# The DRAM round trip of the hidden chunks issued from SyncE's queue instead of ScalarE's

### What does this kernel compute?

```python
def swiglu(h, w_gate, w_up, w_down):
    return (jax.nn.silu(h @ w_gate) * (h @ w_up)) @ w_down

for i in range(DEPTH):
    ...
    f = swiglu(rms_norm(x, norm_gains[i, 2]), ffn_w_gate[i], ffn_w_up[i], ffn_w_down[i])
    x = x + rms_norm(f, norm_gains[i, 3])
```

### What was edited?

The two helpers that issue the store and the reads move from ScalarE's program to SyncE's. In SyncE's queue they stand between the loads: the store of a chunk after the first load of a pass, its reads after the second. The first two passes of loads are unrolled, without store and reads, the loop has eight passes, and the last chunk's store and reads follow the loop, ahead of the last load. In VectorE's loop the rest of the pass's first unit is made ahead of the hidden product and the block transposition instead of behind them.

```diff
--- before.py
+++ after.py
@@ -631,13 +631,32 @@
                     v = w_raw[:, u % RING, :].rearrange("p (t n) -> p t n", t=2)
                     load(u, more, v[:, 0:1, :], down[:, bass.ds(t, 1), :], v[:, 1:2, :], down[:, bass.ds(t + 1, 1), :])
 
+                def hidden_out(c, more=0):
+                    sp.wait_ge(hid_turned, BY_DMA * li + c + more)
+                    sp.dma_start(hid_way[:, :], hid_blocks).then_inc(hid_out, 16)
+
+                def hidden_in(c, more=0):
+                    sp.wait_ge(hid_out, 16 * (BY_DMA * li + c) + more * 16)
+                    for b in range(4):
+                        rows = slice(32 * b, 32 * b + 32)
+                        sp.dma_start(hid_there[rows, :].rearrange("p (a e) -> p a e", a=4),
+                                     hid_way[:, P * b:P * b + P].rearrange("(a i) e -> i a e", a=4)).then_inc(hid_in, 16)
+
                 load_gu(u, 0, 0, 0)
                 load_gu(u + 1, 0, 4, 0)
-                with sp.Fori(0, NCH - 1) as i:
-                    load_gu(u + 2, i * 3, 0, (i + 1) * FCH)
-                    load_gu(u + 3, i * 3, 4, (i + 1) * FCH)
-                    load_down(u + 4, i * 3, i * 2)
+                for i in range(2):
+                    load_gu(u + 2 + 3 * i, 0, 0, (i + 1) * FCH)
+                    load_gu(u + 3 + 3 * i, 0, 4, (i + 1) * FCH)
+                    load_down(u + 4 + 3 * i, 0, 2 * i)
+                with sp.Fori(0, NCH - 3) as i:
+                    load_gu(u + 8, i * 3, 0, (i + 3) * FCH)
+                    hidden_out(1, i)
+                    load_gu(u + 9, i * 3, 4, (i + 3) * FCH)
+                    hidden_in(1, i)
+                    load_down(u + 10, i * 3, i * 2 + 4)
                 u += 2 + 3 * (NCH - 1)
+                hidden_out(BY_DMA)
+                hidden_in(BY_DMA)
                 load_down(u, 0, 2 * (NCH - 1))
                 u += 1
             chunks = col_units(3072)
@@ -1133,17 +1152,6 @@
                     act.wait_ge(hid_in, 64 * (BY_DMA * n["ffn"] + c) + more * 64)
                     act.activation(in_order(ht_head), arrived, ACT.Copy).then_inc(hidt_head, 1)
 
-                def hidden_out(c, more=0):
-                    act.wait_ge(hid_turned, BY_DMA * n["ffn"] + c + more)
-                    act.dma_start(hid_way[:, :], hid_blocks).then_inc(hid_out, 16)
-
-                def hidden_in(c, more=0):
-                    act.wait_ge(hid_out, 16 * (BY_DMA * n["ffn"] + c) + more * 16)
-                    for b in range(4):
-                        rows = slice(32 * b, 32 * b + 32)
-                        act.dma_start(hid_there[rows, :].rearrange("p (a e) -> p a e", a=4),
-                                      hid_way[:, P * b:P * b + P].rearrange("(a i) e -> i a e", a=4)).then_inc(hid_in, 16)
-
                 head(u + RING)
                 act.wait_ge(rstd_done, n["rstd"])
                 silu(u + 2)
@@ -1151,18 +1159,14 @@
                 hidt_first()
                 silu(u + 4, bank=4)
                 head(u + 2 + RING)
-                hidden_out(1)
                 head(u + 3 + RING)
-                hidden_in(1)
                 head(u + 4 + RING)
                 hidt(1, u + 4)
                 with act.Fori(0, NCH - 3) as i:
                     head(u + 5 + RING, i)
                     silu(u + 7, i)
                     head(u + 6 + RING, i)
-                    hidden_out(2, i)
                     head(u + 7 + RING, i)
-                    hidden_in(2, i)
                     hidt(2, u + 7, i)
                 v = u + 3 * (NCH - 3)
                 head(v + 5 + RING)
@@ -1997,9 +2001,9 @@
                 if widen:
                     b_widened(0)
                 with dve.Fori(0, NCH - 3) as i:
+                    rest(u + 5 + RING, i)
                     hidden(2, i)
                     blocks_turned(2, i)
-                    rest(u + 5 + RING, i)
                     rest(u + 6 + RING, i)
                     rest(u + 7 + RING, i)
                     hidt(2, i)
```

### What does the profiler show before the change?

The page is one execution under the profiler, slowest core; times in us unless marked ns, Lnnn a source line. Parts: engine busy times, 40 slices in busy tenths (PEclk is TensorE's granted clock), DMA queues, the critical chain, the costliest instruction groups (busy, mean ns, idle before and its releaser), DMA issues.

```text
span 1376.4 us, 20363 instructions
## 1 busy us (share of the span) xinstructions
PE 1351.8 (98%) x6689; PEld 1101.7 (80%) x6689; DVE 1018.6 (74%) x1925; ACT 796.6 (58%) x1556; POOL 177.1 (13%) x323
## 2 busy tenths in 40 slices
PE   7999999999999999999999999999999999999998
PEld 6788888887887888879888888888888888777667
DVE  6978666669566666669766666699887777789976
ACT  6676654547665655448656554566665455575344
POOL 4100000000111000002000000001049992000000
PEclk9999999999999999999999999999999999999999
DMA  8534766675433767773326677744357666553132
GB/s 282 166 121 136 231 217 218 215 257 187 143 94 112 246 213 220 233 226 123 123 90 224 214 225 231 237 159 163 124 177 231 225 214 215 169 182 122 62 122 92
DMA packets 180308, 249.22 MB, mean 181 GB/s; under 512 B 10392, under 2 KB 124640, under 8 KB 180240
## 3 DMA queue, kind: packets, MB, share of 16 engines
q1 hardware_dynamic: 152352, 224.05, 50.2%
q10 hardware_dynamic: 25920, 18.89, 4.6%
q0 software_dynamic: 1968, 5.43, 1.4%
HBM read 237.84 MB, written 10.49 MB: 180 GB/s over the span
## 4 chain that ended last, share of the span: by engine, by line
PE 46%; DVE 6%; ACT 2%; issue 1%; DMA 0%; ACTq 0%; DVEq 0%
PE ps L2094 11%; PE ps L2096 11%; PE ps L2095 11%; PE ps L2100 2%; PE ps L2108 2%; PE ps L2104 2%; PE ps L2372 1%; DVE w_rest L1380 1%; ACT w_head L829 1%; PE ps L2431 1%; DVE w_rest L1378 1%; DVE x L1443 1%; PE ps L2360 1%; DMA k_t<-hid_way 0%; PE ps L2124 0%
## 5 line engine op out<-in xcount | busy, mean ns | idle before, releaser
L2094 PE MATMUL ps<-w_head,xt_head 128*128 128x512 f32 (+1 forms) x1200 | 467.0, 389 | 4.3 <-DVE w_rest L1380 2.3
L2096 PE MATMUL ps<-w_head,xt_rest 128*128 128x512 f32 (+1 forms) x1200 | 459.7, 383 | 0.0
L2095 PE MATMUL ps<-w_rest,xt_head 128*128 128x512 f32 (+1 forms) x1200 | 459.1, 383 | 0.0
L1380 DVE SCALAR_TENSOR_TENSOR w_rest<-w_raw,gain_t,w_head 128x512 fp32r<-128x512 f32 (+1 forms) x596 | 416.7, 764 | 5.7 <-ACT w_head L829 4.7
L829 ACT ACTIVATE w_head<-w_raw,gain_t 128x512 fp32r<-128x512 f32 (+1 forms) x596 | 375.1, 700 | 69.4 <-DMA w_raw<-in_ffn_w_up_dram 23.3
L2094 PEld LDWEIGHTS ps<-w_head,xt_head 128*128 128x128 f32 x1200 | 226.0, 188 | 51.3 <-issue 5.5
L2096 PEld LDWEIGHTS ps<-w_head,xt_rest 128*128 128x128 f32 x1200 | 225.8, 188 | 44.9
L2095 PEld LDWEIGHTS ps<-w_rest,xt_head 128*128 128x128 f32 x1200 | 226.2, 188 | 41.4
L829 ACT ACTIVATE w_head<-w_raw 128x1024 fp32r<-128x1024 f32 x124 | 124.7, 1053 | 81.5 <-PE ps L2096 75.9
L1378 DVE TENSOR_TENSOR w_rest<-w_raw,w_head 128x1024 fp32r<-128x1024 f32 x124 | 146.8, 1223 | 6.9 <-ACT w_head L829 6.4
L1970 DVE SCALAR_TENSOR_TENSOR hid<-ps,rstd_x,gate_s 128x256 f32<-128x256 f32 x88 | 38.6, 480 | 119.5 <-ACT gate_s L1124 119.5
(11 more groups left out here) (496 smaller groups left out, 1571.7 us busy)
## 6 DMA issues: line engine op xcount, KB each, us to landing
w_raw<-in_ffn_w_gate_dram SPq DMA_DIRECT2D x88, 512.0 KB, 4.3
w_raw<-in_ffn_w_up_dram SPq DMA_DIRECT2D x88, 512.0 KB, 5.8
w_raw<-in_ffn_w_down_dram SPq DMA_DIRECT2D x88, 512.0 KB, 6.2
w_raw<-in_a_w_in_dram SPq DMA_DIRECT2D x48, 512.0 KB, 4.8
w_raw<-in_b_w_in_dram SPq DMA_DIRECT2D x24, 512.0 KB, 4.8
w_raw<-in_w_in_dram SPq DMA_DIRECT2D x24, 512.0 KB, 4.7
hid_way<-q_t ACTq DMA_DIRECT2D x36, 256.0 KB, 2.0
k_t<-hid_way ACTq DMA_DIRECT2D x144, 64.0 KB, 5.0
```

What stands on the lines that cost most here:

```text
L1380: ins = dve.scalar_tensor_tensor(w_rest[:, s, w], raw(u)[:, w], by, hd, ALU.mult, ALU.subtract)
L2094: pe.matmul(out_, hd, wh, start=first, stop=False)
L2095: pe.matmul(out_, hd, wr, start=False, stop=False)
L2096: return pe.matmul(out_, rt, wh, start=False, stop=last)
```

### How fast was the old version?

| | |
|---|---|
| median of three runs | 1378.08 us (1377.48 to 1379.27) |
| profiled execution, its own time | 1378.08 us |
| span in the profile | 1376.4 us |
| TensorE (PE) busy | 1351.8 us, 98% |
| VectorE (DVE) busy | 1018.6 us, 74% |
| ScalarE (ACT) busy | 796.6 us, 58% |
| granted TensorE clock | 1.0 |
| DMA | 249.22 MB, mean 181 GB/s |

### Faster or slower?

The kernel now needs 2.6% more time.

The changed kernel takes 1413.82 us (1409.04 to 1419.41, four runs) against 1378.45 us for the kernel before on the same chip: ratio 1.0259, 95% interval 1.0217 to 1.0300, slower. The profiled execution took 1413.38 us; its span is 1411.7 us against 1376.4, and the mean granted clock of TensorE is 0.994 instead of 1.0.

What follows compares the result with a forecast made beforehand. The prediction took TensorE to bound the kernel and added 2 us for the four feed-forward stages: 1378.1 + 2, given as 1380.0 us, range 1376.0 to 1387.0, with chances of 0.12 faster, 0.46 same, 0.42 slower.

Steps and rivals of the forecast that it cites:

- TensorE bounds the stage: Feed-forward loops: TensorE's matmuls run without a gap, so a shorter chain wins at most about 3 us, 0.2% of the time.
- The first pass of each stage: Store behind a weight load: chunk ready at 171.8, 1.8 us late, or near 170, just in time; 0.5 us per stage, 2 us.
- In the later passes: Feed-forward passes after the first: VectorE's earlier subtraction lets the load ahead of the store leave earlier; the slack holds.
- The slack of one pass, 3.7 us: First pass of layer 0, kernel before: from the turned chunk's rest (165.55, taking 0.69) to TensorE's first product at 169.95.
- One microsecond lost in each of 36 passes: Feed-forward passes: the case of every pass losing 1 us, giving 1414 us, thought unlikely.

### Why was the prediction wrong?

The main cause of the slowdown is the place of the weight loads against the round trip of a hidden chunk through DRAM. The change lets a load of 1 MB go ahead of the store and another ahead of the reads. The first chunk of each stage that takes this way then comes too late. In the passes behind it the closed chain from one turned chunk to the next (next unit's head and rest, hidden product, transposition, store, reads, next chunk's head) takes longer than TensorE's pass, in layer 0 from 16.36 to 17.57 us against 16.32. With nothing else altered in the changed kernel but the whole round trip issued ahead of the three loads of a pass, it took 1374.9 us instead of 1413.8, and TensorE's waits for the chunk fell from 25.5 us to 0.3.

The steps of the prediction:

- *TensorE bounds the stage, and a shorter chain can win only about 3 us.* Right. With the round trip ahead of the loads the kernel was 4 us faster than before (ratio 0.9966, interval 0.9953 to 0.9979), at 1374.9 us; the prediction had named 1375.5 as what a chain without waits would give.
- *The first pass of each stage: the store leaves behind a load, and the chunk is 1.8 us late or just in time; 0.5 us for each of four stages, 2 us.* The mechanism was right and layer 0 close: the chunk was ready at 171.62 (forecast 171.8), and TensorE waited 1.30 us. The term was too small: the four first passes cost 1.30, 1.18, 2.22 and 6.20 us of waits, 10.9 us of the 25.5. The slack was read in layer 0 alone, and in layer 3, where the load ahead of the reads waited for slowed rests (below), the wait was 6.20 us. The sum of the prediction, 1378.1 + 2, is 1380.1 and not 1380.0, which changes nothing.
- *In the later passes the load ahead of the store leaves earlier, thanks to VectorE's earlier rest, and the slack holds.* This is the step that failed: it put the later passes at nothing, and they cost 14.6 us of waits. It held the earlier load for a help, and it is the harm: in the kernel before the load left 2.8 us behind the store, and now its bytes stand in front of the store's. VectorE's new order alone, with store and reads still in ScalarE's queue, cost 27.5 us (1406.5): the load starts ahead of the store (by 2.0 us in the third pass of layer 0), and the store's median landing went from 2.0 to 3.9 us. With that load held until the store had landed, the same order took 1382.9 us, and the store 2.0 again. So the load ahead of the store makes most of that cost; the order and the hold together leave 3.9 us over the kernel before.
- *The slack of one pass, 3.7 us, stands for the later ones, as if each pass were separate.* This was taken for granted. In the kernel before, the second pass of layer 0 had only 2.0 us, and the passes hang together: ScalarE makes a turned chunk's head ahead of the next unit's head, so a late chunk delays the next hidden product, and with it the next chunk. Whether lateness dies out or stays hangs on that loop against the pass: it was 0.33 us over in the second pass of layer 0, and over in each of the next five. With the next heads and rests made ahead of the chunk's, the kernel took 1395.9 us; the waits of the four first passes stayed (11.3 us) and those of the later passes fell from 14.6 us to 3.2. That edit also starts the load sooner, so its share is not separated.
- *No price was set on TensorE's clock.* A mean granted clock of 0.994 is about 8.5 us of the run (0.006 of 1411.7, an estimate). In the 5 us in which TensorE stood idle in layer 3 and the 5 after it, the granted clock was 0.75 and 0.56, and a product then took 0.63 us instead of 0.39.
- *One microsecond lost in each of 36 passes would make 1414 us, unlikely.* The time came out there (1413.8) by chance, as the loss was not so spread: 18 waits, half of their 25.5 us in four waits of layer 3, and the rest of the time in slower products behind them.

Why layer 3 lost most (17.0 of 34.8 us of longer stages): GpSimd works there on tables for the last block, and the rests of VectorE are slowed. A rest of a unit that takes 2.74 us in layer 0 took up to about twice that; on the timeline of the changed kernel in layer 3 (the second line is the hidden product that comes behind such a rest):

```profile
1091.98 5.60 DVE L1384 SCALAR_TENSOR_TENSOR w_rest<-w_raw,gain_t,w_head 128x512 fp32r<-128x512 f32 x4
1097.51 0.86 DVE L1974 SCALAR_TENSOR_TENSOR hid<-ps,rstd_x,gate_s 128x256 f32<-128x256 f32 x2
```

With the new order such a rest stands ahead of the hidden product, so the chain grows by it; and a late rest holds the load that stands ahead of the reads in SyncE's program (in the first pass of layer 3 the two loads were issued 6.28 us apart, at 1060.27 and 1066.55, in layer 0 2.64 us apart, and the reads behind them ended in TensorE's longest wait, 6.2 us). Slow rests alone do little harm. The kernel before had them too (two units' rests in 10.6 to 11.1 us instead of 5.35) and took 153.9 us for the stage. With the new order and the load held behind the store some took 3.6 to 6.1 us, and the stage 155.0; with the round trip ahead of the loads some took 3.4 to 4.6, and the stage 152.7. The Trainium skill says on the page "SBUF — State Buffer", section "SBUF: two separate sides", that VectorE and GpSimd share a port pair as an exclusive lock, which also holds for a VectorE operation with two SBUF inputs against a GpSimd operation that reads SBUF. The rests have such inputs, and 5.60 us beside a busy GpSimd agrees with it, but no run here shows that it is that port.

The rival was that the move to the shared queue is the cause by itself. It fell in its simple form. VectorE's new order alone costs 27.5 us without the move. Putting only the store ahead of the load in the changed kernel (store 2.1 us again) left it at 1418.6 us, as the reads then took 5.4 us behind the loads. And with store and reads in the shared queue, but ahead of the loads, nothing was lost (1374.9). The queue does count as a program order: with VectorE's old order the move cost 88.7 us (1467.7), since a store behind a load also waits for what that load waits for. The Trainium skill's page "DMA: Bandwidth & Descriptors", section "Issuing engines are not separate DMA queues", says that DMAs of different issuing engines run on the same 16 engines and interleave; the trace agrees, by the 3.9 us store in ScalarE's queue beside a load in SyncE's.

Left open: how much of layer 3's loss in the changed kernel is the slow rest ahead of the hidden product and how much the loads held by it (with the load behind the store such rests cost the stage 1.1 us, but store and reads were then in ScalarE's queue).

### What carries over to other kernels?

Before moving or freeing a load, ask what its bytes will stand in front of: a short transfer on the way to the bottleneck belongs ahead of the bulk loads, in issue order, and here a separate queue did not protect it (3.9 us against 2.0 for the store). Look for the loop: follow a late item through each engine's program order until it reaches its own successor, and compare that loop with the bottleneck's period; slack counted in one pass need not be there in the next. Where the bottleneck is TensorE, add the clock that it loses after an idle stretch to the price of a wait.

### What did the hardware show?

A store of 256 KB landed in a median of 2.0 us with no load ahead of it, in 3.9 us beside a 1 MB load in another queue and in 4.7 us behind it in the same one. Four reads of 64 KB with nothing ahead of them landed in a median of 1.9 us, against 5.0 among loads in the kernel before. The four instructions that make one unit's rest on VectorE took 5.60 us in one pass instead of 2.74 while GpSimd was busy. In layer 3, behind a wait of 6.2 us, a TensorE product took 0.63 us instead of 0.39.
